# The second half of the tokens is finished tile by tile, earlier in the engines' orders

### What does this kernel compute?

```
def rmsnorm(x, w):
    xf = x.astype(jnp.float32)
    y = xf * lax.rsqrt(jnp.mean(xf * xf, axis=-1, keepdims=True) + EPS)
    return (y * w.astype(jnp.float32)).astype(x.dtype)

def reference(x, norm_w, w_in, sinks, conv_w, conv_b, w_out, rel_bias, final_norm_w):
    for l in range(DEPTH):
        hn = rmsnorm(x, norm_w[l])
        proj = jnp.einsum('bsd,de->bse', hn, w_in[l])
...
        attn = swa_sink_attention(q, k, v, sinks[l], rel_bias)
        conv = short_gated_conv(h, c_gate, b_gate, conv_w[l], conv_b[l])
        mixed = jnp.concatenate([attn * jax.nn.silu(g_attn),
                                 conv * jax.nn.silu(g_conv)], axis=-1)
        x = x + jnp.einsum('bse,ed->bsd', mixed, w_out[l])
    return rmsnorm(x, final_norm_w)
```

### Which lines change?

ScalarE's two last squares of half 1 move one quarter earlier, to quarters 0 and 1 of step 220; the four scalings and the four stores of `y_back[1]` move from steps 221 and 222 to quarters 2 and 3 of step 220 and quarters 1 and 2 of step 221, each store right behind its scaling. VectorE's four variances move to quarter 3 of step 219 and quarters 0 to 2 of step 220, and its four `finish_1` to the four quarters of step 220. Nothing else changes.

```diff
@@ ScalarE
-                        if (i, q) == (6, 0) and quarter in (1, 2):
-                            square_y(17 + quarter, 2, quarter + 1)
-                        if (i, q) == (6, 1) and quarter < 2:
-                            scale_back(1, quarter)
-                        if (i, q) == (6, 2) and quarter < 2:
-                            scale_back(1, 2 + quarter)
-                        if (i, q) == (6, 2) and quarter >= 2:
-                            store_back(1, 2 * quarter - 4)
-                            store_back(1, 2 * quarter - 3)
+                        if (i, q) == (6, 0) and quarter < 2:
+                            square_y(18 + quarter, 2, quarter + 2)
+                        if (i, q) == (6, 0) and quarter >= 2:
+                            scale_back(1, quarter - 2)
+                            store_back(1, quarter - 2)
+                        if (i, q) == (6, 1) and quarter in (1, 2):
+                            scale_back(1, 1 + quarter)
+                            store_back(1, 1 + quarter)
@@ VectorE
+                        if (i, q, quarter) == (5, 3, 3):
+                            y_variance(0)
+                        if (i, q, quarter) == (6, 0, 0):
+                            y_variance(1)
+                            finish_1(0)
                         if (i, q, quarter) == (6, 0, 1):
-                            y_variance(0)
-                            y_variance(1)
+                            finish_1(1)
+                            y_variance(2)
+                        if (i, q, quarter) == (6, 0, 2):
+                            y_variance(3)
+                            finish_1(2)
                         if (i, q, quarter) == (6, 0, 3):
-                            finish_1(0)
-                            finish_1(1)
-                        if (i, q, quarter) == (6, 1, 0):
-                            y_variance(2)
-                            y_variance(3)
-                        if (i, q) == (6, 1) and quarter >= 2:
-                            finish_1(quarter)
+                            finish_1(3)
```

### What did one profiled run look like?

The page is one execution under the profiler, slowest core; times in us unless marked ns, Lnnn a source line. Parts: engine busy times, 40 slices in busy tenths (PEclk is TensorE's granted clock), DMA queues, the critical chain, the costliest instruction groups (busy, mean ns, idle before and its releaser), DMA issues.

```text
span 1341.4 us, 16542 instructions
## 1 busy us (share of the span) xinstructions
PE 1327.9 (99%) x6038; PEld 1098.0 (82%) x6038; DVE 916.2 (68%) x1140; ACT 540.6 (40%) x944; POOL 89.1 (7%) x151
## 2 busy tenths in 40 slices
PE   9999999999999999999999999999999999999997
PEld 8887788888888888888888888888888888888886
DVE  7899776324578459985589745998439896665376
ACT  7854632322233433434334343344323444322444
POOL 1222121000000000000000000000000221100001
PEclk9999999999999999999999999999999999999999
DMA  9779995988898998879987799788898978899778
GB/s 362 304 264 372 355 374 154 311 310 317 299 293 244 303 303 272 236 213 308 314 288 243 242 309 283 252 256 245 296 348 290 334 251 290 295 311 359 270 259 302
DMA packets 167888, 390.01 MB, mean 291 GB/s; under 512 B 77920, under 2 KB 90240, under 8 KB 146176
## 3 DMA queue, kind: packets, MB, share of 16 engines
q1 hardware_dynamic: 148272, 322.08, 71.7%
q0 software_dynamic: 18240, 62.92, 12.8%
q10 hardware_dynamic: 1296, 3.96, 0.8%
HBM read 294.18 MB, written 98.93 MB: 293 GB/s over the span
## 4 chain that ended last, share of the span: by engine, by line
PE 89%; DVE 6%; issue 2%; DMA 1%; ACT 1%; POOL 0%; SPq 0%; POOLq 0%; DVEq 0%; ACTq 0%
PE banks L2035 85%; PE banks L2064 1%; DVE x_main L1365 1%; PE banks L2076 1%; DVE w_ring L1352 1%; DMA x_park<-e 1%; PE banks L1995 1%; PE banks L2085 1%; PE banks L2086 1%; DMA z<-in_x_t_dram 1%; DVE raw L1450 0%; DVE z L1474 0%; DVE raw L1462 0%; DVE e L1510 0%; ACT x_main L1002 0%
## 5 line engine op out<-in xcount | busy, mean ns | idle before, releaser
L2035 PE MATMUL banks<-x_main,w_ring 128*128 128x512 f32 x2352 | 551.2, 391 | 1.9 <-DVE x_main L1365 1.2
L2035 PEld LDWEIGHTS banks<-x_main,w_ring 128*128 128x128 f32 x2352 | 437.5, 188 | 93.9 <-issue 3.6
L971 ACT ACTIVATE w_ring<-raw 128x1024 fp32r<-128x1024 f32 x223 | 235.5, 1056 | 544.0 <-PE banks L2035 536.2
L1352 DVE TENSOR_TENSOR w_ring<-raw,w_ring 128x1024 fp32r<-128x1024 f32 x223 | 272.7, 1223 | 214.4 <-ACT w_ring L971 213.0
L2035 PE MATMUL banks<-x_far,w_ring 128*128 128x512 f32 x1680 | 393.5, 391 | 0.1
L2035 PEld LDWEIGHTS banks<-x_far,w_ring 128*128 128x128 f32 x1680 | 312.9, 188 | 65.1 <-DVE e L1510 0.5
L2035 PE MATMUL banks<-w_ring,x_main 128*128 128x512 f32 (+1 forms) x1020 | 230.9, 387 | 0.3 <-DVE e L1510 0.3
L2035 PEld LDWEIGHTS banks<-w_ring,x_main 128*128 128x128 f32 x1020 | 189.8, 188 | 39.6 <-DVE e L1510 0.7
L506 POOL DMA_DIRECT2D x_park<-x_main x104 | 55.9, 538 | 1007.0 <-DVE x_main L1365 1006.9
L1002 ACT ACTIVATE x_main<-z 128x512 fp32r<-128x512 f32 x104 | 64.9, 624 | 110.9 <-issue 84.3
L1365 DVE TENSOR_TENSOR x_main<-z,x_main 128x512 fp32r<-128x512 f32 x104 | 71.1, 685 | 35.5 <-ACT x_main L1002 35.4
(11 more groups left out here) (163 smaller groups left out, 852.8 us busy)
## 6 DMA issues: line engine op xcount, KB each, us to landing
x_far<-x_park SPq DMA_DIRECT2D x84, 1024.0 KB, 6.5
x_main<-x_park SPq DMA_DIRECT2D x84, 1024.0 KB, 6.1
raw<-in_w_blocks_dram SPq DMA_DIRECT2D x127, 512.0 KB, 5.7
x_park<-x_main POOLq DMA_DIRECT2D x104, 512.0 KB, 5.9
q_cur<-qkv_park SPq DMA_DIRECT2D x64, 128.0 KB, 5.0
z<-mix_park SPq DMA_DIRECT2D x16, 512.0 KB, 7.6
z<-in_x_dram SPq DMA_DIRECT2D x6, 1024.0 KB, 12.8
x_park<-e POOLq DMA_DIRECT2D x8, 512.0 KB, 6.2
```

The lines of the kernel that those rows point to most:

```text
L971: act.activation(w_ring[:, n % NW, :, 0, :], raw[:, c, k:k + 2, :], ACT.Copy).then_inc(w_hi_ready, 1)
L1352: dve.tensor_tensor(w_ring[:, n % NW, :, 1, :], raw[:, c, k:k + 2, :], w_ring[:, n % NW, :, 0, :], ALU.subtract).then_inc(w_lo_ready, 1)
L2035: op = pe.matmul(bank, left, right, start=(first and i == 0), stop=(kt == HK - 1 and i == 2), skip_group_check=goes_on)
```

### What were the times without the change?

| what | value |
|---|---|
| time, median of 3 runs | 1342.64 us (1342.61 to 1342.78) |
| profiled execution, span | 1341.4 us (no time of its own is given beside it) |
| TensorE busy (matmuls) | 1327.9 us, 99% |
| VectorE busy | 916.2 us, 68% |
| ScalarE busy | 540.6 us, 40% |
| GpSimd busy | 89.1 us, 7% |
| chain that ended last | TensorE 89%, VectorE 6%, DMA 1%, ScalarE 1% |
| TensorE's share of busy time in the last of 40 slices | 0.7 |

### What did the forecast say?

The prediction took TensorE to bound the kernel's end: 1342.64 us, plus 2.0 us of pause, less 0.2 us for earlier stores, gave 1344.4 us, range 1343.1 to 1345.6.

### What happened to the run time?

The kernel needs nearly the same time, 0.15% more.

The changed kernel takes 1344.76 us (median of 20 runs, 1343.96 to 1346.19) against 1342.85 us for the kernel before (20 runs, 1341.80 to 1343.80): 1.91 us longer, a ratio of 1.0015 with a 95% interval of 1.0009 to 1.0021. Its profiled execution took 1345.39 us with a span of 1343.6 us.

A forecast was written before the change was run, and what follows sets the result against it.

The forecast's parts named there:

- There was nothing to spare: Last step (n = 223): VectorE's low weights ended at 1318.72 us, TensorE's weight loads using them began at 1318.78.
- VectorE's new order, 9.2 us and 0.4 us of wait for GpSimd: VectorE from 1310.22: sums, variances, four finishes, step 222's low weights, 9.2 us; waiting for GpSimd's roots adds about 0.4 us.
- the 2.0 us: TensorE's pause before the last step, its low weights ending near 1320.9 instead of 1318.72: about 2 us added.
- Nothing later gives it back: After the pause, TensorE has 12.9 us of work left behind 1320, then the fixed closing chain, so the delay stays.
- The credit of 0.2 us for earlier stores: Closing stretch, DMA share 0.89 over the last 22 us: earlier stores ease the queues, 0.2 us taken off.
- The rival that the pause would cost TensorE its full clock: After the pause some 3 us of remaining products run at half rate, 1346.0 us; slower by over 0.2%, chance 0.18.

### Why was the prediction right, and where it was not?

**The main cause.** TensorE pauses ahead of the last step (step 223) because VectorE's program now has four finishes of token half 1 (a finish is VectorE's two scaling operations for one token tile), instead of two, in front of that step's low weights. With VectorE's part of the change alone the kernel took 1344.64 us, against 1344.76 us for the whole change and 1342.86 us without it, and the trace had the same pause of 1.64 us between products. With the finishes of tiles 2 and 3 put back behind the low weights, and all else as changed, the last step began 8.27 us after step 220 instead of 10.06 (8.15 in the kernel before), and the time was 1343.40 us. With one of the two put back it was 8.73 us, 1.33 us sooner: what one finish takes. The two finishes are 2.66 us together, and 1.91 us of that delayed the last step. The other 0.75 us went mostly into waits that VectorE had had in this stretch: 0.47 us for the high weights of step 222, 0.44 us for a root and some 0.1 us for the high weights of step 223 in the kernel before, one wait of 0.41 us in the changed one. One finish gives the same account: 1.33 less 0.75 is the 0.58 us (8.73 less 8.15) by which that kernel's last step was late.

**"There was nothing to spare."** The prediction read this from the end of the low weights (1318.72) and the start of the loads that use them (1318.78) in the kernel before. This step held: the last step's weight loads came 1.91 us later and the last scaling 1.92 us. The 0.06 us between the two rows is no reserve either, for where TensorE plainly waits, in the changed kernel, the loads begin as close behind the low weights (1320.91 against 1320.86). What the prediction left out is why the low weights stood where they did. The high weights of step 223 take the place of step 220's in the ring of three, so ScalarE has to wait until TensorE is done with step 220, and VectorE then waits for ScalarE. Rows of the kernel before, the low weights of step 222 and the high ones of step 223:

```profile
1311.98 1.23 DVE L1352 TENSOR_TENSOR w_ring<-raw,w_ring 128x1024 fp32r<-128x1024 f32 x1 [0.47 <-ACT w_ring L971]
...
1316.40 1.06 ACT L971 ACTIVATE w_ring<-raw 128x1024 fp32r<-128x1024 f32 x1 [3.03 <-PE banks L2035]
```

The high weights were done at 1317.46, the low ones began at 1317.50, and VectorE's row ahead of them had ended at 1317.39. So VectorE itself had some 0.1 us to spare, and less work ahead of the low weights could not have brought them forward.

**VectorE's new order, 9.2 us and 0.4 us of wait for GpSimd.** The prediction summed durations of single rows, from VectorE's last two sums of half 1 (1310.22) to the low weights. Its terms make 9.6 us; it went on with 1319.7, which is 9.5, and called the difference of its two ends, 1320.9 and 1318.72, about 2 us where it is 2.2. Measured: 9.20 us, from 1310.44 to 1319.64, the 0.41 us wait for the root included. The term was 0.4 us too large, because a row's duration reaches into the next row (the one at 1318.31 lasts 0.74 us, and the next starts 0.66 us behind it). That the 2.0 us came so close to the 1.91 us measured is in part the luck of rounding down. ScalarE had the high weights ready at 1317.80, 1.84 us before VectorE took them up. The Trainium skill, "PSUM — Partial Sum Buffer", section "Engine vs sequencer instructions", says that the queues of ScalarE, VectorE and GpSimd are strictly first in, first out; the trace agrees, with those 1.84 us in which ready work stood behind finishes that only stores waited for.

**"Nothing later gives it back."** Held: the delay of 1.91 us at step 223 is still 1.92 us at the last scaling and 2.0 us at the end of the span (32.75 less 30.77, good to 0.1). Behind the pause TensorE is busy until the last tile, and from its last scaling to the end the two kernels take the same time within that 0.1 us.

**The credit of 0.2 us for earlier stores.** The prediction took 0.2 us off because stores that go out earlier would ease the queues ahead of the last tile's stores. This is the term that failed. The queues were eased as forecast, the DMA share over the closing stretch falling from 0.89 to 0.71, but from the last scaling to the end it is 6.71 us after and 6.65 before. With half 1's stores left out altogether it was 6.71 us as well, and the time 1342.98 us. The stores did not set the end: in the kernel before all of them were done by 1340.0, 1.4 us ahead of the span's end, and with half 1's stores left out 1.7 us ahead. What ended last is a drain at the end of GpSimd's program, 7.05 us from its last root on, until 1341.2 of 1341.4 in the kernel before. That the drain sets the end is read from the traces; no run varied it. The forecast of 1344.4 us came within 0.4 us of the 1344.76 us measured; 0.2 of the miss is this credit, another 0.2 the median of the kernel before, 1342.85 us over 20 runs instead of 1342.64 over three, and 0.1 the other way the pause.

**The rival that the pause would cost TensorE its full clock.** It did not come true. The granted clock was 1.00 from 1310 to 1330, over the pause and the products behind it, and twelve products took 2.88 us behind the pause as they did in the kernel before.

**ScalarE's part**, the earlier squares, scalings and stores on its own queue, was not priced in the prediction. It delays the high weights of the last step by 0.13 us (5.90 us after step 220 instead of 5.77, with the finishes put back), and 0.12 us of that reaches TensorE when VectorE is not later still. In the changed kernel itself it is hidden behind VectorE's delay.

### What carries over to other kernels?

When work is moved earlier in an in-order engine's program, look at what then stands behind it: here two finishes that only stores wait for were put ahead of the one operation for which the busy engine had nothing to spare, and 1.91 of their 2.66 us came out as a delay; VectorE's own waits took up the rest. Before moving stores forward to relieve a busy queue, leave them out once: if the end does not move, as here (6.71 against 6.65 us from the last scaling on), their order is worth nothing. Find what ends last by the last operation of every engine's program, too: here it was GpSimd's drain, and the stores were done 1.4 us before the end. For effects of a microsecond or two, compare traces from a common instruction near the change on, since the start of step 220 alone moved by 1.4 us between executions.

### What was not expected of the hardware?

- A pause of 1.64 us between products, in the midst of dense work, left the granted clock at 1.00.
- A drain at the end of GpSimd's program takes 7.05 to 7.06 us in all six profiled executions. It begins with GpSimd's last root, which itself takes 0.55 us (1334.17 in the kernel before), and ends about 0.2 us before the span does, with all stores done.
- The last store of 256 KB on ScalarE's queue takes 3.0 us to land in the kernel before (DMA share 0.82 from 1330 us to the end) and 3.2 us with half 1's stores left out (0.61), while SyncE's stores of the same size went from 3.6 to 2.5 us. The Trainium skill, "DMA: Bandwidth & Descriptors", section "Anatomy of one DMA — SWDGE (gpsimd) path", puts a fixed part of about 2 us, mostly the confirmation of the write, on a transfer; that is stated of another issuing path than the one used here. In these traces the DMA engines are busy until about 1339.4 in the kernel before and 1338.5 with half 1's stores left out, and SyncE is past its wait for all stores at 1339.9 and 1339.1, so that no more than some 0.7 us stand behind the last bytes. Most of the 3 us passes while the last tile's four stores, 1 MB, move at 360 to 390 GB/s together (from 1336 to 1338 us without half 1's stores).
- A store that ScalarE issues holds up its next computation although the store itself only has to be issued. In the changed kernel's timeline the issue of half 1's second store runs from 1316.30 to 1316.64, and the high weights of step 223 begin 0.10 us behind it; the scalings behind the first and the third store begin 0.10 us behind the issue as well (1315.12 behind 1314.67 and 0.35, 1319.31 behind 1318.87 and 0.34). The profile puts the wait of the high weights down to TensorE; yet they begin 5.89 us after step 220 (1316.74 less 1310.85), against 5.77 before (1316.40 less 1310.63) and 5.77 with ScalarE's order left as it was. That it is this store, and not the scaling ahead of it, is not shown by a run of its own.

```profile
1316.30 0.34 ACTq L1208 DMA_DIRECT2D out_dram<-z  x1
```
